# Moving most of a small projection from the tail of a decoder step into its expert blocks

## The edit

Parts 0 and 1 of the projection run in block 22, parts 2 (the samples) and 3 in block 23, 4 and 5 in block 24, and 6 in block 25; one part stands behind gate and up, the other at the end of the block. Parts 7 and 8 stay behind the last down, now both ahead of `h2_rows(0)`. The operands are loaded ahead of block 22's weights. The outputs need room before the experts are done, so the last blocks use fewer weight slots (`GU_LATE`, `DN_LATE`), and a load waits for the block that last used its slot. ScalarE takes the seven parts out in the same blocks. Where the output goes and where the second half of the gate weights lies change with it. The path of the last pair's rows by way of DRAM is as before.

```diff
+GU_LATE = [0, 1, 4, 2, 3, 6, 4]
+DN_LATE = [3, 0, 1, 2, 4, 3, 0, 1, 2, 4]
+DN_LOOP = [3, 0, 1, 4]
...
+def before(slot, b):
+    return max([c for c in range(b) if slot(c) == slot(b)])
...
+PP_BLOCKS = {22: (0, 1), 23: (2, 3), 24: (4, 5), 25: (6,)}
+PP_TAIL = (7, 8)
...
-        pp = [at(R_dn + t * D, D) for t in range(4)] + [at(R_d3, D)]
+        pp = [at(R_gu + 3 * GU + t * D, D) for t in range(4)] + [at(R_samp, D)]
...
-        w_ple = [at(R_gu + (2 + h) * GU, KT, 512) for h in range(2)]
+        w_ple = [at(R_gu + 2 * GU, KT, 512), at(R_dn, KT, 512)]
...
+        PP_BANK = [PS[3]] * PP_TAIL[-1] + [PS[2]]
...
-            for b in range(HEAD - NGU):
-                sp.wait_ge(s_up_done, b + 1)
-                load_gate_up(gu_slot(b + NGU), bass.ds(b + NGU, 1))
-                if b >= 1:
-                    sp.wait_ge(s_Y_ready, b)
-                    load_down(dn_slot(b + 6), bass.ds(b + 6, 1))
+            for b in range(NGU, HEAD):
+                if b == min(PP_BLOCKS):
+                    sp.dma_start(w_pp, a["ple_proj_w"][0].rearrange("(k p) n -> p k n", p=P)).then_inc(ld_wo1_pp, 16)
+                    sp.dma_start(pT, a["pT"]).then_inc(ld_wo1_pp, 16)
+                sp.wait_ge(s_up_done, before(gu_slot, b) + 1)
+                load_gate_up(gu_slot(b), bass.ds(b, 1))
+                if b > NGU:
+                    sp.wait_ge(s_Y_ready, before(dn_slot, b - 1) + 1)
+                    load_down(dn_slot(b - 1), bass.ds(b - 1, 1))
...
-                    sp.wait_ge(s_Y_ready, used if s < U - 1 else i * U + HEAD)
-                    load_down(s, bass.ds(e, 1))
+                    sp.wait_ge(s_Y_ready, i * U + (HEAD - U + 1 + s if s < U - 1 else HEAD))
+                    load_down(DN_LOOP[s], bass.ds(e, 1))
...
-            sp.dma_start(w_pp, a["ple_proj_w"][0].rearrange("(k p) n -> p k n", p=P)).then_inc(ld_wo1_pp, 16)
-            sp.dma_start(pT, a["pT"]).then_inc(ld_wo1_pp, 16)
...
                 gate_up(gu_slot(b), b % 4)
+                for j in PP_BLOCKS.get(b, ())[0:1]:
+                    pleproj(j)
...
                 act_rows(b)
+                for j in PP_BLOCKS.get(b, ())[1:]:
+                    pleproj(j)
...
-            down(3, 3)
+            down(DN_LOOP[3], 3)
+            pleproj(PP_TAIL[0])
+            pleproj(PP_TAIL[1])
...
-            for j in range(len(PP_PARTS) - 1):
-                pleproj(j)
             h2_rows(0)
-            pleproj(len(PP_PARTS) - 1)
             gates(0)
```

More of the change, by code:

```diff
@@ L66, in z_count, with turn @@
     return NC_ + 1 + Z_ORDER.index(name)
+GU_LATE = [0, 1, 4, 2, 3, 6, 4]
+DN_LATE = [3, 0, 1, 2, 4, 3, 0, 1, 2, 4]
+DN_LOOP = [3, 0, 1, 4]
 def gu_slot(b):
-    return b % NGU if b < HEAD else (b - HEAD) % U
+    if b >= HEAD:
+        return (b - HEAD) % U
+    return b % NGU if b < HEAD - len(GU_LATE) else GU_LATE[b - HEAD + len(GU_LATE)]
 def dn_slot(b):
-    return (0, 1, 2, 4, 5, 6, 3)[b % NDN] if b < HEAD else (b - HEAD) % U
-LOOP_GU = [sum(gu_slot(b) == s for b in range(HEAD)) for s in range(U)]
-LOOP_DN = [sum(dn_slot(b) == s for b in range(HEAD)) for s in range(U)]
+    if b >= HEAD:
+        return DN_LOOP[(b - HEAD) % U]
+    return (0, 1, 2, 4, 5, 6, 3)[b % NDN] if b < HEAD - len(DN_LATE) else DN_LATE[b - HEAD + len(DN_LATE)]
+def turn(slot, b):
+    return sum(slot(c) == slot(b) for c in range(b + 1))
+def before(slot, b):
+    return max([c for c in range(b) if slot(c) == slot(b)])
+LOOP_GU = [sum(gu_slot(b) == s for b in range(HEAD)) for s in range(U)]
+LOOP_DN = [sum(dn_slot(b) == s for b in range(HEAD)) for s in DN_LOOP]
+assert all(before(gu_slot, HEAD + s) <= HEAD - NGU + 1 + s for s in range(U))
+assert all(before(dn_slot, HEAD + s) <= HEAD - NGU + 2 + s for s in range(U - 1)) and dn_slot(HEAD - 1) == DN_LOOP[U - 1]
+PP_BLOCKS = {22: (0, 1), 23: (2, 3), 24: (4, 5), 25: (6,)}
+PP_TAIL = (7, 8)
 GU = KT * 2 * FF
@@ L159, in build @@
         R_dt = region(2 * TOK)
-        R_small = region(1032)
+        R_small = region(1040)
         R_d3 = region(2 * D)
@@ L267, in small @@
             sm[0] += n
-            assert sm[0] <= R_small + 1032
+            assert sm[0] <= R_small + 1040
             return r
@@ L579, in _ @@
             load_up(gu_slot(6), bass.ds(6, 1))
-            for b in range(HEAD - NGU):
-                sp.wait_ge(s_up_done, b + 1)
-                load_gate_up(gu_slot(b + NGU), bass.ds(b + NGU, 1))
-                if b >= 1:
-                    sp.wait_ge(s_Y_ready, b)
-                    load_down(dn_slot(b + 6), bass.ds(b + 6, 1))
-            sp.wait_ge(s_Y_ready, HEAD - NGU)
+            for b in range(NGU, HEAD):
[7 more added lines that the diff above has]
+                    load_down(dn_slot(b - 1), bass.ds(b - 1, 1))
+            sp.wait_ge(s_Y_ready, before(dn_slot, HEAD - 1) + 1)
             load_down(dn_slot(HEAD - 1), bass.ds(HEAD - 1, 1))
@@ L594, in _ @@
                     e = sp.value_load(btab[0:1, bass.ds(i * U + (HEAD + s), 1)], min_val=0, max_val=NE - 1)
-                    used = sp.value_load(btab[0:1, bass.ds(i * U + (NB + 8 + s), 1)], min_val=HEAD - NGU + 1, max_val=NB - U + 1)
+                    used = sp.value_load(btab[0:1, bass.ds(i * U + (NB + 8 + s), 1)], min_val=HEAD - NGU + 2, max_val=NB - U + 1)
                     sp.wait_ge(s_up_done, used)
                     load_gate_up(s, bass.ds(e, 1))
-                    sp.wait_ge(s_Y_ready, used if s < U - 1 else i * U + HEAD)
-                    load_down(s, bass.ds(e, 1))
+                    sp.wait_ge(s_Y_ready, i * U + (HEAD - U + 1 + s if s < U - 1 else HEAD))
+                    load_down(DN_LOOP[s], bass.ds(e, 1))
             sp.wait_ge(s_up_done, HEAD)
             sp.wait_ge(s_Y_ready, HEAD)
-            sp.dma_start(w_pp, a["ple_proj_w"][0].rearrange("(k p) n -> p k n", p=P)).then_inc(ld_wo1_pp, 16)
-            sp.dma_start(pT, a["pT"]).then_inc(ld_wo1_pp, 16)
             ple_rows = a["ple_gate_w"][0].rearrange("(k p) n -> p k n", p=P)
-            sp.dma_start(w_ple[0], ple_rows[:, :, 0:512]).then_inc(ld_wple[0], 16)
             def load_h(t):
                 sp.dma_start(h1[:, t, :], h_dram[t * P:(t + 1) * P, :]).then_inc(yg_full[t], 16)
+            sp.dma_start(w_ple[0], ple_rows[:, :, 0:512]).then_inc(ld_wple[0], 16)
             load_h(0)
@@ L1067, in pleproj @@
                     pe.wait_ge(ld_wo1_pp, 48)
-                if j >= 4:
-                    pe.wait_ge(s_pp_out, j - 3)
-                bank = PS[(j + 3) % 4]
+                elif j < PP_TAIL[-1]:
+                    pe.wait_ge(s_pp_out, j)
+                bank = PP_BANK[j]
                 for k in range(2):
@@ L1187, in _ @@
                     pe.wait_ge(s_uT_ready, b + 2)
-                pe.wait_ge(w_full[gu_slot(b)], 32 * (b // NGU + 1))
+                pe.wait_ge(w_full[gu_slot(b)], 32 * turn(gu_slot, b))
                 gate_up(gu_slot(b), b % 4)
+                for j in PP_BLOCKS.get(b, ())[0:1]:
+                    pleproj(j)
                 if b >= 2:
@@ L1195, in _ @@
                     pe.wait_ge(s_actT_ready, b)
-                    pe.wait_ge(d_full[dn_slot(b - 1)], 16 * ((b - 1) // NDN + 1))
+                    pe.wait_ge(d_full[dn_slot(b - 1)], 16 * turn(dn_slot, b - 1))
                     if b >= 2:
@@ L1220, in _ @@
                     pe.wait_ge(s_actT_ready, i * U + (HEAD + s))
-                    pe.wait_ge(d_full[(s - 1) % U], i * 16 + 16 * (LOOP_DN[(s - 1) % U] + (s >= 1)))
+                    pe.wait_ge(d_full[DN_LOOP[(s - 1) % U]], i * 16 + 16 * (LOOP_DN[(s - 1) % U] + (s >= 1)))
                     pe.wait_ge(s_ysb_free, i * U + (HEAD + s - 1))
-                    down((s - 1) % U, (s - 1) % 2)
+                    down(DN_LOOP[(s - 1) % U], (s - 1) % 2)
                     pe.wait_ge(s_act_ready, i * U + (HEAD + s + 1))
@@ L1226, in _ @@
             pe.wait_ge(s_actT_ready, n * U + HEAD)
-            pe.wait_ge(d_full[3], n * 16 + 16 * LOOP_DN[3])
+            pe.wait_ge(d_full[DN_LOOP[3]], n * 16 + 16 * LOOP_DN[3])
             pe.wait_ge(s_ysb_free, n * U + (HEAD - 1))
-            down(3, 3)
+            down(DN_LOOP[3], 3)
+            pleproj(PP_TAIL[0])
+            pleproj(PP_TAIL[1])
             def h2_rows(i):
@@ L1265, in gates @@
                         pe.wait_ge(ld_wple[h], 16 + 16 * h)
-                        pe.wait_ge(s_pp_out, len(PP_PARTS) - 3 + h)
                     parts = 2 if i == NT - 1 and h else 1
@@ L1500, in take_y, with pp_out @@
                 A(ysb[rows, s // 2, 512:1024], PS[5][S:2 * S, :], ACT.Copy).then_inc(s_ysb_free, 1)
+            def pp_out(j):
+                t, h = PP_PARTS[j]
+                act.wait_ge(s_pp_done, j + 1)
+                if t == 4:
+                    for q in range(4):
+                        ins = A(pp[t][0:NS, q * (D // 4):(q + 1) * (D // 4)], PP_BANK[j][32 * q:32 * q + NS, 0:D // 4], ACT.Copy)
+                else:
+                    ins = A(pp[t][:, h * 512:(h + 1) * 512], PP_BANK[j][:, :], ACT.Copy)
```

(11 more changed lines are left out.)

## The computation

```python
h = h + concat(pool_out, ssd_out) @ w_out
h = h + hier_moe(rmsnorm(h))                     # 32 experts, FF = 256
gate = sigmoid(rmsnorm(h) @ ple_gate_w + ple_gate_b)
h = h + gate * (p @ ple_proj_w)                  # p: rows x 256, ple_proj_w: 256 x 1024
y = rmsnorm(h)
```

## Where the time went without the edit

| What | Value |
|---|---|
| Device time, median of 3 (lowest, highest) | 527.68 us (527.65, 527.85) |
| Span of the profiled execution (not one of the three) | 526.1 us |
| TensorE matmuls busy | 494.8 us, 94% of the span |
| Mean granted TensorE clock | 0.990 of full speed |
| DMA rate in the slices of the expert blocks | 408 to 420 GB/s |
| Expert weights: gate, up, down | 32 loads of 1,024 KB each |
| `pleproj` matmuls (L1077, 32 of them) | first starts at 440.1, last at 455.8 us |

### Its profile

How to read it: one execution, slowest core, us unless ns; L and a number is a source line. 1 busy time by engine, 2 the same in 40 slices (tenths; PEclk the granted TensorE clock), 3 DMA queues, 4 the chain that set the end, 5 groups by cost and what they waited for, 6 DMA issues and landing times.

```text
span 526.1 us, 7879 instructions
## 1 busy us (share of the span) xinstructions
PE 494.8 (94%) x3114; PEld 299.8 (57%) x3114; DVE 234.4 (45%) x544; ACT 155.7 (30%) x320; POOL 115.0 (22%) x169
## 2 busy tenths in 40 slices
PE   5999999999999999899999999999785999999994
PEld 4888886888545446555555555555442553444443
DVE  2178799764334448762222222222211121568545
ACT  1427263224614013212222222222211124444323
POOL 0300057998201002101111111111101122021001
PEclk9999999999999999999999999999999899999998
DMA  8994000400979996799999999999999997970012
GB/s 308 391 341 130 1 1 1 161 11 2 302 294 388 420 376 229 284 412 412 414 417 415 413 418 412 417 415 417 414 417 414 418 410 282 366 310 12 32 41 80
DMA packets 42729, 149.90 MB, mean 285 GB/s; under 512 B 14748, under 2 KB 15388, under 8 KB 33572
## 3 DMA queue, kind: packets, MB, share of 16 engines
q1 hardware_dynamic: 35040, 135.89, 65.8%
q0 software_dynamic: 5152, 8.71, 4.5%
q10 hardware_dynamic: 2500, 4.79, 2.4%
HBM read 143.33 MB, written 17.33 MB: 305 GB/s over the span
## 4 chain that ended last, share of the span: by engine, by line
PE 77%; DMA 11%; DVE 6%; SPq 3%; ACT 1%; issue 1%; ACTq 0%; POOLq 0%; POOL 0%; DVEq 0%
PE PS L1160 16%; PE PS L1273 11%; PE PS L902 10%; DMA mem<-in_exp_w_up 9%; PE PS L1181 9%; PE PS L646 5%; PE PS L686 5%; PE PS L657 5%; PE PS L809 5%; PE PS L1077 3%; DMA mem<-in_w_a 2%; SPq L510 2%; DVE mem L1858 1%; PE PS L1167 1%; PE PS L1047 1%
## 5 line engine op out<-in xcount | busy, mean ns | idle before, releaser
L1160 PE MATMUL PS<-mem 128*64 128x256 f32 x512 | 119.8, 388 | 11.9 <-DMA mem<-in_exp_w_up 11.7
L1161 PE MATMUL PS<-mem 128*64 128x256 f32 x512 | 119.8, 388 | 0.0
L1160 PEld LDWEIGHTS PS<-mem 128*64 128x64 f32 x512 | 68.6, 139 | 47.4 <-DMA mem<-in_exp_w_up 10.2
L2219 DVE TENSOR_TENSOR mem<-PS,mem 64x256 f32<-64x256 f32 x32 | 13.7, 428 | 124.4 <-ACT mem L1494 124.2
L1161 PEld LDWEIGHTS PS<-mem 128*64 128x64 f32 x512 | 68.6, 139 | 0.0
L1181 PE MATMUL PS<-mem 128*64 128x512 f32 x256 | 62.0, 605 | 1.1 <-ACT mem L1500 0.7
L902 PE MATMUL PS<-mem 128*128 128x512 f32 x128 | 57.5, 599 | 0.0
L1273 PE MATMUL PS<-mem 128*128 128x512 f32 (+1 forms) x144 | 56.0, 546 | 0.0
L686 PE MATMUL PS<-mem 128*128 128x260 f32 x192 | 44.3, 386 | 0.0
L1494 ACT ACTIVATE mem<-PS 64x256 f32<-64x256 f32 x32 | 12.1, 377 | 106.7 <-PE PS L1161 106.7
L1273 PEld LDWEIGHTS PS<-mem 128*128 128x128 f32 x144 | 27.0, 190 | 26.6 <-issue 25.8
(11 more groups left out here) (304 smaller groups left out, 617.1 us busy)
## 6 DMA issues: line engine op xcount, KB each, us to landing
mem<-in_exp_w_down SPq DMA_DIRECT2D x32, 1024.0 KB, 24.0
mem<-in_exp_w_gate SPq DMA_DIRECT2D x32, 1024.0 KB, 21.9
mem<-in_exp_w_up SPq DMA_DIRECT2D x32, 1024.0 KB, 23.1
mem<-in_w_out SPq DMA_DIRECT2D x2, 2048.0 KB, 8.6
mem<-in_ple_gate_w SPq DMA_DIRECT2D x2, 2048.0 KB, 17.9
mem<-choice_rows SPq DMA_DIRECT2D x4, 1024.0 KB, 15.4
mem<-in_x_prompt SPq DMA_DIRECT2D x4, 512.0 KB, 13.9
mem<-in_w_v SPq DMA_DIRECT2D x1, 2048.0 KB, 24.8
```

Of the source, the lines that this page charges most:

```text
L1160: pe.matmul(PS[0][0:S, 0:FF], rows_k, gu[slot][:, k, :], start=(k == 0), stop=(k == KT - 1))
L1161: ins = pe.matmul(PS[1][S:2 * S, 0:FF], rows_k, gu[slot][:, KT + k, :], start=(k == 0), stop=(k == KT - 1))
```

## A guess before measuring

The prediction took the last weights' landing through the DMA queue to bound the expert blocks. It summed 527.7 + 3.8 - 1.7 + 2 = 531.8 us and predicted 531.5 us, 8 times in 10 between 527.3 and 534.8.

## Timing with the edit

Change in run time: +0.63%.

The changed kernel takes 532.70 us (median of 5 runs, 531.28 to 533.67) for 527.85 us before (5 runs, 527.65 to 529.71): a ratio of 1.0063, 95% interval 1.0041 to 1.0086. It is slower by 3.3 us (2.2 to 4.5) by that ratio, which is the more cautious reading: the two medians lie 4.85 us apart, and against the median of 31 later runs of the kernel before (528.86 us) it is 3.84 us. The time lies inside the predicted range. The profiled execution took 532.70 us and spans 530.9 us, at a mean granted clock of 0.984.

What follows compares the result with a forecast made beforehand.

Steps and rivals of the forecast that it cites:

- the weights' landing ends the blocks: Expert blocks: TensorE waits for weights from block 24 on; the last up weights, landing at 430.74 us, set the blocks' end at 440.20.
- the operands push it back by 3.8 us: DMA queue ahead of block 22's weights: operands of 1024 and 520 KB at 416 GB/s delay every later landing, plus 3.8 us.
- the parts cost little in blocks 22 to 25: Blocks 22 to 25: seven parts moved from the tail cost little, as TensorE has some 11 us of waits there.
- The work moved: Seven projection parts leaving the tail for blocks 22 to 25: 12.7 us of TensorE work, at 1.81 us a part.
- the return of the last rows by way of DRAM leaves at most 1.7 us to gain: Tail: the last pair's first half is summed at 452.50 us, so the gates start at best some 1.7 us sooner: minus 1.7.
- the idle in the tail costs 2 us of clock: Tail: TensorE idles about 8.7 us and its clock drops, as after an earlier idle of 4.43 us; plus 2 us, an estimate.
- the time ends on the other side if the queue absorbs the loads: Rival: early operands cause no delay, the clock holds in the tail, only 1.7 us counts: 526.0 us; faster by over 0.2%: 0.13.

## Afterwards

### Why the prediction was right, and where it was off

The changed kernel is slower by 0.63% (0.41 to 0.86%) because the projection's operands, 1,544 KB, stand ahead of the weights of blocks 22 to 31 in a DMA queue that already runs at 408 to 421 GB/s through these blocks. In the profiles the time from block 0's first matmul to the last block's rose from 214.04 to 217.19 us. With the operands loaded early but every part of the projection back in the tail, it was 217.41 us and the device time 531.63 us; with the operands late and the seven parts in the blocks, where they compute on other data, 214.28 us and 528.05 us. So the place of the loads makes the delay, not the parts or the fewer weight slots.

- **That the weights' landing ends the blocks, and the operands push it back by 3.8 us.** Right in kind and a little large in size: the time between the two block starts grew by 3.15 us, and by 3.37 and 3.35 us in two further kernels that load the operands as early (all parts back in the tail; nine extra matmuls in the tail). The 3.8 is bytes over rate; why 0.4 to 0.7 us of it did not show is open. On the span's axis the last landing is 3.95 us later, but 0.80 us of that is a later start of block 0, which the change does not touch. The Trainium skill says on its page "DMA: Bandwidth & Descriptors", under "Two DMAs through the same engine are not ordered", that within one queue of one DMA engine descriptors start in order, though pipelined; these traces agree, as bytes put ahead of block 22 delay the landing for block 31, by 3.15 us from block 0 on.

- **That the parts cost little in blocks 22 to 25, where TensorE has some 11 us of waits.** The cost is right, the place of the waits is not: before, 11.2 us of waits stand ahead of blocks 24 to 28 (0.50, 2.61, 1.52, 2.13 and 4.43 us), and only the first two of them, 3.1 us, within blocks 22 to 25. The parts put TensorE behind, and it waited for weights first ahead of block 28 (2.38 us), so the later waits were filled too. The work moved was also given as 12.7 us, with the sample part at the price of a full one; at the 1 us given for that part it is 11.9, and the sum does not use it. TensorE's waits on weights fell from 11.7 to 3.8 us, and without the operands ahead of them the blocks took 0.24 us more than before.

- **That the return of the last rows by way of DRAM leaves at most 1.7 us to gain.** Right as a bound. From the end of the blocks to the first gates it is 15.06 us for 16.10, a gain of 1.04: TensorE now waits for the rows (9.00 us of idle), and the transposes behind that wait took 1.12 us at the lower clock. With nine extra matmuls in that idle, whose result nothing reads, and the operands late, the transposes took 0.66 us, and the chains put the first gates 24.12 us after the last block's start (454.90 - 430.78) for 25.60 before (456.39 - 430.79), a gain of 1.48. So the 1.7 was 0.66 us too large: some 0.45 of that is the transposes at the lower clock (1.11 us for 0.66 in the chain), and why the remaining 0.2 did not come is open.

- **That the idle in the tail costs 2 us of clock.** The cost is there: 1.86 us in the first half of the gates, the matmuls with the gate weights behind the first transposes, at a granted clock of 0.50, or 1.2 GHz, until shortly before 463 us. With all parts back in the tail as cover, that half took 6.87 us, as before. The page "TensorE: Matmul & The Clock Gate" of the Trainium skill, Part 1, says that the default state is throttled and that activity releases the throttle; the windows agree, at 0.50 from 453 us on, while TensorE idled, and 1.00 from 463 us on, within the gates. But the long idle is not needed for it. With the nine extra matmuls in the gap the clock held through the transposes and then fell in one profile (8.79 us for the first half of the gates); with the operands late as well, and idles of nearly the same length, it held (7.11 us). What decides between the two is open. That the idle counts all the same is suggested by the mean granted clock: with the gap filled it was 0.987 to 0.998 in ten executions, and in the five of the changed kernel 0.984 to 0.987.

- **That the time ends on the other side if the queue absorbs the loads.** It did not: the queue had no room at 408 to 421 GB/s. Every kernel with early operands is slower than before (ratios 1.0032, 1.0038 and 1.0063), and neither of the two with late operands is (0.9975 and 0.9969).

The sum was 3.8 - 1.7 + 2 = 4.1 us; the profiles show 3.15 - 1.04 + 1.86 = 3.97 us from block 0 to the end of the first half of the gates, and the timed runs 3.3 us (2.2 to 4.5). That the two sums come so close is in part luck: the delay was put 0.65 us too high and the gain 0.66 us too high, and the two cancel.

### What to carry to other kernels

Work that fills one engine's waits was nearly free here as long as its operands did not join the stream that the engine waits for (0.24 us against 3.15): count the bytes ahead of the last transfer that matters before counting the cycles. And before work is taken out of a tail, find when the result that follows it is ready: here that was 1.1 us before TensorE came to it, so 12 us of work taken away gave back 1.0 us, and 1.5 with the clock kept up, and what was taken away had kept the clock up.

### What the runs showed that was not expected

- The clock fell in a stretch in which TensorE had idled only 1.11 and 0.79 us, and in another kernel, with idles of 1.20 and 0.80 us at the same instructions, it held. The difference was 1.7 us in the first half of the gates (8.79 and 7.11 us). Each is one profiled execution, the first the slowest and the second the quickest of ten.

- The same thing happens ahead of block 0, in instructions that no kernel here changes. In the kernel with nine extra matmuls in the tail and early operands, four matmul records took 3.57 us where they took 1.96 us before, at a granted clock of 0.57 from 207 to 211 us for 1.00, and block 0 started at 218.38 us for 216.75. With the operands late and seven parts in the blocks they took 3.43 us, also at 0.57, and block 0 started at 218.45 us. The first line is of the kernel with the extra matmuls, the second of the kernel before:

```profile
207.35 3.57 PE L1073 MATMUL PS<-mem 128*128 128x512 f32 x4 [0.18 <-DVE mem L2114]
```

```profile
207.27 1.96 PE L1047 MATMUL PS<-mem 128*128 128x512 f32 x4 [0.18 <-DVE mem L2080]
```

- With 9 us of idle behind it the tail of the changed kernel is only 0.85 us longer than before (96.16 and 95.31 us from the last block's start), since the sooner gates (-1.04 us) offset more than half of what the lower clock costs (+1.86 us).
